# Splitting attention's last weight halves one unit later, moving one up-projection block, and filling the norm with products

### Which function is being tuned?

```python
x = x + 0.5 * gate1 * swiglu1(adaln1(rms_norm(x)))
h = adaln2(rms_norm(x))
q, k, v, gates = split(h @ w_in)
o_nsa = compressed(8 heads) + selected(8 heads) + windowed(8 heads)
o_fox = forgetting_attention(8 heads)
y = (sigmoid(g_nsa) * (o_nsa @ w_up_nsa) + sigmoid(g_fox) * (o_fox @ w_up_fox)) @ w_o
x = x + gate2 * y
x = x + 0.5 * gate3 * swiglu2(adaln3(rms_norm(x)))
out = rms_norm(x)
```

### What does the change do?

A half that is cast in turn u is now subtracted in turn u+1. The three halves of turn 20 are spread over turns 20, 21 and 22. The first up-projection block (12 products of the forgetting heads) is issued ahead of the last unit's transposes. In the norm, five products of ones into an unused bank stand before the first and before the fifth column sum, and eleven after the last. The helper `busy` was there already.

```diff
--- before.py
+++ after.py
@@ -229,8 +229,7 @@
 FOX_DONE = 1 + HEADS
 INVERSES = 4
 FOX_OUT = FOX_DONE + 3
-AHEAD_AT = 20
-UP_HALF_AT = {8: (0, 0), 9: (0, 1), 10: (1, 0), 11: (1, 1)}
+UP_HALF_AT = {8: (0, 0), 9: (0, 1), 10: (1, 0), 11: (1, 1), 20: (2, 0), 21: (2, 1), 22: (3, 0)}
 STACKS_BY_VECTOR = 3
 Q_SPLIT_AT = (2, 3, 4, 5)
 
@@ -1259,9 +1258,6 @@
                 elif u in UP_HALF_AT:
                     i, half = UP_HALF_AT[u]
                     weight_high(UP_AT + i, (half,))
-                elif u == AHEAD_AT:
-                    weight_high(UP_AT + 2)
-                    weight_high(UP_AT + 3, (0,))
             heads_high(0)
             weight_high(UP_AT + 3, (1,))
             for i in range(OUT_AT, OUT_AT + 2):
@@ -2147,12 +2143,9 @@
                     query_low(Q_SPLIT_AT.index(u))
                 elif u == FOX_OUT:
                     heads_low(1)
-                elif u in UP_HALF_AT:
-                    i, half = UP_HALF_AT[u]
+                if u - 1 in UP_HALF_AT:
+                    i, half = UP_HALF_AT[u - 1]
                     weight_low(UP_AT + i, (half,))
-                elif u == AHEAD_AT:
-                    weight_low(UP_AT + 2)
-                    weight_low(UP_AT + 3, (0,))
             heads_low(0)
 
             dve.wait_ge(p_["own_taken"], OWN_CHUNKS + 1)
@@ -2637,7 +2630,12 @@
             own_chunk(5)
             scores(1)
             scores(2)
+            o_fox = [part[:, 4:8] for part in o_t]
             for u in range(ATT_N):
+                if u == ATT_N - 1:
+                    pe.wait_ge(p_["max"], ATT_N - 1)
+                    pe.wait_ge(p_["o_dve"], 1)
+                    rows_by(ps_at(2), o_fox, (UP_AT,))
                 transpose_unit(u)
                 if u + 3 < ATT_N:
                     scores(u + 3)
@@ -2646,12 +2644,8 @@
                     values_unit(u - 1)
             values_unit(ATT_N - 1)
 
-            o_fox = [part[:, 4:8] for part in o_t]
-
+            rows_by(ps_at(3), o_fox, (UP_AT + 1,))
             pe.wait_ge(p_["max"], ATT_N)
-            pe.wait_ge(p_["o_dve"], 1)
-            rows_by(ps_at(2), o_fox, (UP_AT,))
-            rows_by(ps_at(3), o_fox, (UP_AT + 1,))
             pe.wait_ge(p_["o_dve"], 2)
             for h in range(NH):
                 rows_by(ps_at(h), [part[:, 0:4] for part in o_t], (UP_AT + 2 + h,))
@@ -2675,11 +2669,14 @@
 
             def square_total(i):
                 for n in range(NT):
+                    if (i, n) in ((0, 0), (0, 4)):
+                        busy(5, 3)
                     pe.wait_ge(p_["sq"], NT * i + n + 1)
                     mm = pe.matmul(ps[:, 0, 0:P], ones_f[:], (x2_sq, x3_sq)[i][:, n, :], start=n == 0, stop=n == NT - 1)
                 mm.then_inc(p_["sq_mm"], 1)
 
             square_total(0)
+            busy(11, 3)
 
             def hidden_t(c):
```

### What does the profiler show before the change?

The page is one execution under the profiler, slowest core; times in us unless marked ns, Lnnn a source line. Parts: engine busy times, 40 slices in busy tenths (PEclk is TensorE's granted clock), DMA queues, the critical chain, the costliest instruction groups (busy, mean ns, idle before and its releaser), DMA issues. The chain is left out here.

```text
span 1130.6 us, 13778 instructions; the slowest of 8 cores (1125.8 to 1130.6 us)
## 1 busy us (share of the span) xinstructions
PE 1075.6 (95%) x5166; PEld 895.6 (79%) x5166; DVE 776.7 (69%) x1048; ACT 496.8 (44%) x751; POOL 273.4 (24%) x211
## 2 busy tenths in 40 slices
PE   5899999999999999989999999999999897898997
PEld 4687788888888888877788887889997676776786
DVE  4798956767676765578796887600268876478896
ACT  4454433333333333333435553221047764567774
POOL 0100345455455555000002122651000233300000
PEclk8999999999999999999999999999999899999999
DMA  8820667686867653987547541321368410189980
GB/s 257 274 77 4 221 188 231 205 224 191 238 197 223 194 184 103 276 231 221 175 155 202 180 143 52 113 65 34 112 234 282 154 38 1 38 263 337 339 308 19
DMA packets 64305, 197.36 MB, mean 175 GB/s; under 512 B 6640, under 2 KB 7920, under 8 KB 57200
## 3 DMA queue, kind: packets, MB, share of 16 engines
q1 hardware_dynamic: 64240, 196.49, 56.0%
HBM read 173.14 MB, written 21.23 MB: 172 GB/s over the span
## 5 line engine op out<-in xcount | busy, mean ns | idle before, releaser
L2296 PE MATMUL ps<-r_main,r_z 128*128 128x512 f32 x616 | 241.5, 392 | 9.3 <-DVE r_main L1518 7.4
L2297 PE MATMUL ps<-r_main,r_z 128*128 128x512 f32 x616 | 240.7, 391 | 0.0
L2298 PE MATMUL ps<-r_main,r_z 128*128 128x512 f32 x616 | 240.6, 391 | 0.0
L1350 POOL TENSOR_TENSOR r_z<-f_main,r_z 128x512 fp32r<-128x512 f32 x103 | 146.2, 1420 | 225.8 <-ACT r_z L839 225.8
L839 ACT CAST r_z<-f_main 128x512 fp32r<-128x512 f32 x127 | 77.9, 621 | 174.0 <-PE ps L2298 135.3
L2296 PEld LDWEIGHTS ps<-r_main,r_z 128*128 128x128 f32 x616 | 116.2, 189 | 36.5 <-DVE r_main L1518 9.1
L1962 DVE TENSOR_TENSOR tile_float32r<-tile_float,tile_float32r 128x1024 fp32r<-128x1024 f32 x106 | 125.1, 1232 | 18.2 <-ACT tile_float32r L1119 17.9
L2298 PEld LDWEIGHTS ps<-r_main,r_z 128*128 128x128 f32 x616 | 116.2, 189 | 24.1
L2297 PEld LDWEIGHTS ps<-r_main,r_z 128*128 128x128 f32 x616 | 116.3, 189 | 23.9
L2401 PE MATMUL ps<-r_main 128*128 128x512 f32 x308 | 120.7, 392 | 4.5 <-issue 2.7
L1119 ACT CAST tile_float32r<-tile_float 128x1024 fp32r<-128x1024 f32 x106 | 104.5, 1048 | 35.1 <-DMA tile_float<-in_w_tail 18.7
(11 more groups left out here) (286 smaller groups left out, 1921.6 us busy)
## 6 DMA issues: line engine op xcount, KB each, us to landing
tile_float<-in_w_tail SPq DMA_DIRECT2D x53, 1024.0 KB, 8.3
f_main<-in_ada SPq DMA_DIRECT2D x56, 512.0 KB, 7.5
act_d<-f_main SPq DMA_DIRECT2D x77, 256.0 KB, 2.3
f_main<-act_d SPq DMA_DIRECT2D x35, 512.0 KB, 6.0
f_main<-in_wg SPq DMA_DIRECT2D x10, 1024.0 KB, 6.1
f_main<-in_wu SPq DMA_DIRECT2D x10, 1024.0 KB, 6.1
f_w<-in_wo SPq DMA_DIRECT2D x20, 512.0 KB, 4.5
f_r<-in_ada SPq DMA_DIRECT2D x16, 512.0 KB, 15.3
```

Source lines behind the costliest of these rows:

```text
L1350: pool.tensor_tensor(prod_lo_t[slot], source_of(g), prod_hi_t[slot].bitcast(F32), ALU.subtract).then_inc(s["wl"], 1)
L2296: pe.matmul(out, wh, hi, start=start, stop=False, skip_group_check=True)
L2297: pe.matmul(out, wh, lo, start=False, stop=False, skip_group_check=True)
L2298: return pe.matmul(out, wl, hi, start=False, stop=stop, skip_group_check=True)
```

### What were the times without the change?

| what | value |
|---|---|
| median of the timed runs | 1156.17 us |
| profiled execution | 1132.33 us, span 1130.6 us, mean granted clock 0.986 |
| TensorE busy | 1075.6 us (95%) |
| VectorE, ScalarE busy | 776.7 us (69%), 496.8 us (44%) |
| 940 to 960 us (turns with one half each, then without) | TensorE busy 15.59 of 20.00 us, clock 1.00 |
| 960 to 980 us (windowed units) | TensorE 20.00 of 20.00 us, VectorE 8.50, ScalarE 11.51, clock 1.00 |
| 980 to 990 us (after turn 20) | TensorE 7.09 of 10.00 us, clock 0.83 |
| 1016 to 1024 us (the norm) | TensorE 3.19 of 8.00 us, clock 1.00, DMA share 1.01 |
| 1024 to 1029 us (start of the last SwiGLU) | TensorE 4.79 of 5.00 us, clock 0.66, DMA share 0.97 |
| 1040 to 1060 us (last SwiGLU) | TensorE 20.00 of 20.00 us in 89 products, clock 1.00, DMA share 0.98 |

### Did it help?

Change in run time: -1.0%.

The changed kernel is faster: the ratio is 0.9896 with a 95% interval of 0.9866 to 0.9926, which is 1.0% or some 12 us (8.5 to 15.4 us of 1150). Over 22 runs each the medians are 1125.68 us against 1149.72 us, the lowest times 1123.37 us against 1132.28 us. In some runs part of the cores are granted less clock and the time is longer; the medians count these runs and the ratios here do not, so the 24 us between the medians are not the worth of the change. Twelve runs of the changed kernel lie between 1123.37 and 1125.99 us, eight of the kernel before between 1132.28 and 1135.35 us: 9 to 10 us apart. The level goes with the granted clock: the 1156.17 us of the first table and the profiled 1132.33 us are the same kernel, and a time can only be compared with times of the same level.

The account below looks back on a forecast made before the run. TensorE was taken to bound the kernel, held by VectorE where the change acts. Gains of 3.5 + 4.2 + 1.0 = 8.7 us, less one for DMA, gave 1156.2 - 7.7 = 1148.5 us, range 1144 to 1154.

Parts of the forecast that it names:

- the fills: Norm: eleven cover the 2.80 us wait, SwiGLU starts at full clock, the second five delay the norm; net 1.0 us.
- the right cause of the main gain: Turns splitting a half: VectorE waits 2.24 us for ScalarE's cast, its copy comes late; TensorE waited 8.7 us in six places.
- the base: Whole kernel: 1156.2 us, the time before the change from which the prediction subtracted 7.7 us.
- the early turns: Five smaller TensorE waits, 5.8 us together: subtracting a turn later gains 3.5 us.
- the smaller waits: Five TensorE waits, 5.8 us together; some 2.3 us kept because the last subtraction stands behind the heads' split in turn 12.
- Turn 20: Turns 20 to 22: the 2.9 us wait goes, with about 1.5 us of slow clock; 4.2 us after a small loss.
- feared to be too full for one half per turn: Turns 20 to 23: ScalarE and VectorE, nearly full, keep delaying copies; with weight loads and fills' 0.7 us, 1157 us.
- The up-projection block ahead of the last unit: Around the last attention unit: the block only changes places on a busy TensorE, worth 0.
- The first half of the step: Norm: the second five fills end after the squares are there and push column sums and norm back some 0.7 us.
- the 1.7 us of recovered clock: Start of the last SwiGLU: 5 us at clock 0.66 lose 1.7 us, which full clock would regain.
- The one microsecond taken off for the DMA: Whole kernel: one taken off 8.7 us, as DMA share is 0.98 to 1.01 and a shorter path leaves weights less time.
- The forecast sum of 8.7 us: Profiled run: 3.5 us early turns, 4.2 us turns 20 to 22, 1.0 us norm.

### Why was the prediction right about the waits and wrong about the fills and in its time?

The main cause of the gain: before, VectorE subtracted a weight half in the same turn of the attention loop in which ScalarE cast it. It waited 2.24 us for the cast, with its own copy of the next transposed blocks queued behind, and TensorE, which bounds the loop, then waited for that copy: 8.7 us in six places, five of them behind such a subtraction and one, of 0.4 us, behind the split of the heads' output. With the subtraction one turn later only this last 0.4 us is left. With the subtractions of turns 8 to 11 moved alone the kernel took 0.9938 of the time before; with turn 20's three halves spread and subtracted late alone, 0.9956; the product is 0.9894, and the whole change measured 0.9896.

The prediction (1148.5 us, range 1144 to 1154, so 7.7 us faster) forecast the right direction and the right cause of the main gain. The measured 1125.68 us lies outside its range. The step that put it there is the base; of the terms of the sum, the early turns were sized too small and the fills were wrong:

- **The base was the wrong level.** The prediction subtracted from 1156.2 us, three times that agreed within 0.2%, although the profiled execution of the same kernel stood beside them with 1132.33 us (mean granted clock of its slowest core 0.986). Later runs of the kernel before gave 1132.28 us at the lowest, a median of 1149.72 us over 22 runs, and 1157.33 us on a chip where the experiments' cores had mean clocks of 0.944 to 0.972, with 91 to 244 us at a clock of 0.81; in the profiled execution of 1132.33 us no core had any. Close agreement of three runs tells of one level. The centre of the range is off by 22.8 us, and nearly all of it is the base: 1132.33 less 7.7 is 1124.6 us, 1.1 us from the measured median. On which level the new median would fall was chance; the changed kernel without its fills, run once at the lower clock, took 1144.79 us, which lies in the range.
- **Turns 8 to 12 were worth 5.6 us, not 3.5.** The prediction let 2.3 us of the smaller waits stand, because the last early subtraction now stands behind the split of the heads' output in turn 12. TensorE waited 0.39 us there after the change and 0.40 us before. TensorE's distance between transposes across that turn was 4.28 us before and 4.30 us after. The added 1.2 us of subtraction found room because VectorE came into the turn earlier: its row maximum began 1.78 us ahead of TensorE's transposes (949.36 and 951.14 us), where it had been 0.23 us (951.55 and 951.78 us).
- **Turn 20 was sized right.** Predicted 4.2 us, measured 4.3 us on a core where the clock had fallen before: 14.8 us from VectorE's row maximum of unit 23 to the attention's end became 10.5 us, once the moved block's 2.8 us are taken out. On the two cores whose clock had not fallen there the stretch took 13.4 to 13.5 us before, so they gained 2.9 us. ScalarE and VectorE, feared to be too full for one half per turn, cost 0.2 us. The later subtraction is what it takes: with the three halves spread but subtracted in their own turns, TensorE waited 0.64 and 2.18 us, in all nearly as long as the 2.91 us before.
- **The up-projection block ahead of the last unit gives nothing**, as predicted: moved alone it measured 1.0002 (0.9981 to 1.0023).
- **The fill products in the norm give nothing that the timed runs show, where 1.0 us was forecast.** The first half of the step held: they push the norm back, by 0.4 us from the last output product to the first SwiGLU product (8.2 to 8.6 us, where 0.7 us was forecast), and the clock in the next 5 us is 1.00 and not 0.66. The step that failed is taking the 1.7 us of recovered clock as time gained. VectorE writes the last normed rows, then waits 0.59 us for a cast and starts the subtractions of the third weight piece at 1024.05 us; TensorE, at full clock, has used up the first two pieces and starts on the third at 1026.56 us:

```profile
1023.11 0.35 DVE L2194 SCALAR_TENSOR_TENSOR tile_float32r<-tile_float,mods,tile_float32r 128x128 fp32r<-128x128 f32 x1 [0.17 <-ACT tile_float32r L1283]
1024.05 3.50 DVE L1958 TENSOR_TENSOR tile_float32r<-tile_float,tile_float32r 128x1024 fp32r<-128x1024 f32 x3 [0.59 <-ACT tile_float32r L1118]
```

```profile
1026.56 0.47 PE L2482 MATMUL ps<-tile_float32r 128*128 128x512 f32 x1 [1.03 <-DVE tile_float32r L1958]
```

  Before, with the clock at 0.66 of full in those 5 us, TensorE got there without a wait. From the last output product to the 25th SwiGLU product both kernels take 15.3 us. The fills added alone measured a ratio of 0.9997 (0.9979 to 1.0016).
- **The one microsecond taken off for the DMA was not needed**: a shorter path was to leave the weights less time to load, but from the first SwiGLU product to the end the kernel takes 103.9 us before and 103.7 us after, at a DMA share of about 1.0 in both.

From the row maximum of unit 1 to the end, core 0 took 9.6 us less. That is 0.85% of 1130.6 us and lies within the interval of the timed ratio (0.74% to 1.34%). It is made of 5.6 us in the early turns, 4.3 us around turn 20, 0.5 us lost between the attention and the SwiGLU, and 0.2 us gained after it. The forecast sum of 8.7 us came close partly by luck: 2.1 us too little in the early turns stood against the 1.0 us of the fills that did not come.

On the half clock: the page TensorE: Matmul & The Clock Gate of the Trainium skill, in its part 1 on the clock gate, gives 426.7 ns from start to start for a product of 512 columns at 1.2 GHz and 215.7 ns at 2.4 GHz. The trace agrees at the low level, where the start of the SwiGLU without fills has three products in 1.28 us (0.43 us each), and at the high one it shows 0.23 us, which is what counts here. On the queued copy: the page Trainium Architecture — The Big Picture of the Trainium skill, section Inside one NeuronCore, says that each engine has its own instruction stream and meets the others only at semaphores. The trace shows what that means inside one stream: the copy, whose input TensorE had written at 942.3 us, stood behind a subtraction that waited until 944.53 us for another engine.

What stays open: whether the fills pay where less clock is granted. On one such chip, in one profiled execution each, the stretch from the last output product to the end took 118.0 us (median of the cores) with the fills alone and 119.2 us with only the moved block, but both had stretches at a clock of 0.81; on the chips with such stretches, without fills the 25th product came after 15.1 to 16.6 us, with them after 15.3 us on every core. The timed ratio, with its interval of nearly 0.2% each way, neither shows nor excludes that microsecond.

### What carries over to other kernels?

When one engine's result feeds a second engine's side job, put the side job an iteration later: the wait costs nothing where it stands, but everything queued behind it comes late, and that is what the bounding engine waits for. Before counting a recovered clock as time, look for the next supplier: here TensorE at full speed ran into VectorE's subtraction after twenty-four products. And when timed runs and the profiled execution of the same kernel differ by 2%, let the range of the forecast span both levels.

### What did the runs show of the hardware that was not expected?

- The fall of the clock after a wait is not the same on every core. After the same wait of 2.9 us behind turn 20, the stretch from the row maximum of unit 23 to the attention's end took 14.6 to 14.9 us on five cores, 13.4 and 13.5 us on two, and 16.1 us on one, in one execution.
- The kernel before took 1132 to 1135 us in eight of its 22 runs beside the changed one, and 1153 to 1161 us in all 18 on one chip; there all eight cores of the kernels tried had mean granted clocks of 0.944 to 0.972. The low means come from stretches at a clock of 0.81: 91 to 244 us of them on each core there, 62 to 198 us on the second chip, 144 us on two cores of the changed kernel's profiled execution, and none in the kernel before at 1132.33 us, although all its eight cores worked.
- Fill products of ones, 512 columns each, cost 0.23 us apiece, and behind them the clock at the start of the SwiGLU was 1.00 on core 0, where it had been 0.66 without them.
